# Expert 3 loaded into the homes of expert 1, expert 2's first slots in half megabytes, and VectorE's lift and norm reordered in the differential attention

## The diff under test

In the expert stage, expert 3 gets the same homes as expert 1 (`SPREAD = (1, 3)`); a semaphore counts the 11 pieces as TensorE uses them for expert 1, and the queue loads each again for expert 3 behind it, ahead of the slots 2 to 5 of expert 2. Experts 1 and 3 leave slots 0 and 1 out. Expert 2's slots 0 and 1 are loaded in eight transfers of half a megabyte, each as TensorE has used that quarter for expert 0, instead of two of 2 MB. GpSimd loads the next layer's cache and row parameters when the homes have been used the second time. On VectorE, lift (2, 0) goes ahead of the last copy of the differential attention, the weight sums move by one iteration, and the norm's two multiplications are done for one token tile at a time; TensorE's transposes wait tile by tile, over two banks. The diff, without the parts that only count semaphores and without the loop over the experts that TensorE unrolls in the first stage:

```diff
+SPREAD = (1, 3)
+HOMES = 11
...
+        first_freed = lsem("first_chunks_freed", 6)
+        homes_freed = lsem("homes_freed", HOMES * len(SPREAD))
...
-        bo_ready = lsem("branch_ready", 2)
+        bo_ready = lsem("branch_ready", 4)
...
-                    if isinstance(e, int) and e == 1 and s == 2:
+                    if isinstance(e, int) and e in SPREAD and s == 2:
                         sp.wait_ge(freed[s], base + before)
                         sp.dma_start(chunk(s, 3), w.rearrange("(p k) n -> k p n", k=4)[3]).then_inc(loaded[s], 16)
...
+                def homes_again(e):
+
+                    used = HOMES * (SPREAD.index(e) - 1)
+                    for n in range(8):
+                        sp.wait_ge(homes_freed, now(homes_freed, used + n + 1))
+                        quarter(n, e)
+                    rows3 = w_e3[li, e, 0:HALF, :].rearrange("(p k) n -> k p n", k=4)
+                    for k in range(2):
+                        sp.wait_ge(homes_freed, now(homes_freed, used + 9 + k))
+                        sp.dma_start(third[k], rows3[k]).then_inc(loaded[SLOTS_E + 2], 16)
+                    sp.wait_ge(homes_freed, now(homes_freed, used + HOMES))
+                    for h in range(2):
+                        sp.dma_start(third_halves[h], rows3[2][:, h * HALF:(h + 1) * HALF]).then_inc(loaded[SLOTS_E + 2], 16)
+
+                def first_again():
+
+                    for s in range(2):
+                        rows4 = w_e1[li, 2, s * HALF:(s + 1) * HALF, :].rearrange("(p k) n -> k p n", k=4)
+                        for k in range(4):
+                            if k < 3:
+                                sp.wait_ge(first_freed, now(first_freed, 3 * s + k + 1))
+                            else:
+                                sp.wait_ge(freed[s], li * PER[s] + USES[s] + 1)
+                            sp.dma_start(chunk(s, k), rows4[k]).then_inc(loaded[s], 16)
...
-                for e, slots in ((2, (0, 1)), (1, (2, 3, 4, 5)), (2, (2, 3, 4, 5))):
-                    for s in slots:
+                first_again()
+                for s in range(2, SLOTS_E):
+                    half(s, 1)
+                homes_again(3)
+                for e in (2, 3):
+                    for s in range(2, SLOTS_E):
                         half(s, e)
-                with sp.Fori(3, NE) as e:
+                with sp.Fori(4, NE) as e:
                     for s in range(SLOTS_E):
                         half(s, e)
...
-                pool.wait_ge(h3_ready, now(h3_ready, 3))
+                pool.wait_ge(homes_freed, now(homes_freed, HOMES * len(SPREAD)))
                 cached(li + 1)
                 head_rows(li + 1)
...
                 def turned(i):
-                    pe.wait_ge(bo_ready, now(bo_ready, 1 if i == 0 else 2))
                     src = sz if i == 0 else bo
-                    for c in range(2):
-                        b = bank(("boT", i, c))
-                        for t in range(NT):
-                            turn(b[:, t * P:(t + 1) * P], src[:, t, c * P:(c + 1) * P], signal=big if t == NT - 1 else None)
+                    if i == 0:
+                        pe.wait_ge(bo_ready, now(bo_ready, 1))
+                    bs = [bank(("boT", i, c)) for c in range(2)]
+                    for t in range(NT):
+                        if i:
+                            pe.wait_ge(bo_ready, now(bo_ready, 2 + t))
+                        for c in range(2):
+                            turn(bs[c][:, t * P:(t + 1) * P], src[:, t, c * P:(c + 1) * P], signal=big if t == NT - 1 else None)
...
                                 if h and k == 3 and s < SLOTS_E:
                                     sig = freed[s]
+                                elif h and k % 4 < 3 and direct and s0 == 0:
+                                    sig = first_freed
+                                elif h and k < KD - 1 and s >= SLOTS_E or h and k < 3 and spread:
+                                    sig = homes_freed
...
-                    up(banks[6], SLOTS_E if isinstance(e, int) and e == 1 else 0, h1_ready)
+                    up(banks[6], SLOTS_E if isinstance(e, int) and e in SPREAD else 0, h1_ready)
...
                     if n == 1:
                         lift(1, 2)
+                    if n == NIT + 1:
+                        lift(2, 0)
                     if n >= 2:
                         h, t = ITERS[n - 2]
                         settle()
...
-                    if 1 <= n <= 8:
-                        weight_sum(3, (n - 1) // 2, (n - 1) % 2)
+                    if 2 <= n <= 9:
+                        weight_sum(3, (n - 2) // 2, n % 2)
...
-                y = rsqrt(st[:, 5, 0:12], 12, HD, between=lambda: lift(2, 0))
+                y = rsqrt(st[:, 5, 0:12], 12, HD)
                 link(V.tensor_scalar(y, y, r_("onemlam"), None, ALU.mult))
-                b4 = bo[:, :, :].rearrange("p t (h n) -> p (t h) n", n=HD)
-                link(V.tensor_tensor(b4, b4, rep(y, 2, HD), ALU.mult))
-                V.tensor_tensor(b4, b4, rep(r_("gdout"), 1, 12), ALU.mult).then_inc(bo_ready, 1)
+                for t in range(NT):
+                    b4 = bo[:, t, :].rearrange("p (h n) -> p h n", n=HD)
+                    link(V.tensor_tensor(b4, b4, rep(y[:, 4 * t:4 * t + 4], 2, HD), ALU.mult))
+                    V.tensor_tensor(b4, b4, rep(r_("gdout"), 1, 4), ALU.mult).then_inc(bo_ready, 1)
                 lift(2, 1)
                 turned(3)
                 lift(2, 2)
```

More of the change, by code:

```diff
@@ L55, with turns_before @@
 SLOTS_E = 6
-PER = [USES[s] + NE - (s < 2) for s in range(SLOTS)] + [NE] * 2 + [1] * 2
-PERL = [LANDS[s] + 16 * (NE - (s < 2)) for s in range(SLOTS)] + [16 * NE] * 2
+SPREAD = (1, 3)
+HOMES = 11
+PER = [USES[s] + NE - (s < 2) * len(SPREAD) for s in range(SLOTS)] + [NE] * 2
+PERL = [LANDS[s] + 16 * NE + (s < 2) * (48 - 16 * len(SPREAD)) for s in range(SLOTS)] + [16 * NE] * 2
+def turns_before(s, e):
+    if s >= 2 or (isinstance(e, int) and e == 0):
+        return e
+    if isinstance(e, int):
+        return e - sum(1 for other in SPREAD if other < e)
+    return e - len(SPREAD)
 XTN = 6 * CE + 16
@@ L530, in half @@
                 def half(s, e):
[L532 to L535, removed]
+                    before = (USES[s] if s < SLOTS else 0) + turns_before(s, e)
                     if s >= SLOTS and isinstance(e, int) and e == 0:
@@ L562, in expert_weights, with quarter @@
                     half(s, 0)
-                def quarter(n):
+                def quarter(n, e=1):
                     s, k = n // 4, n % 4
-                    rows4 = w_e1[li, 1, s * HALF:(s + 1) * HALF, :].rearrange("(p k) n -> k p n", k=4)
+                    rows4 = w_e1[li, e, s * HALF:(s + 1) * HALF, :].rearrange("(p k) n -> k p n", k=4)
                     sp.dma_start(chunk(SLOTS_E + s, k), rows4[k]).then_inc(loaded[SLOTS_E + s], 16)
+                def homes_again(e):
[19 more added lines that the diff above has]
+                            sp.dma_start(chunk(s, k), rows4[k]).then_inc(loaded[s], 16)
                 rows3 = w_e3[li, 1, 0:HALF, :].rearrange("(p k) n -> k p n", k=4)
@@ L1412, in arrive @@
                         if s >= SLOTS_E:
-                            pe.wait_ge(loaded[s], (li + 1) * 64)
+                            pe.wait_ge(loaded[s], (li * len(SPREAD) + SPREAD.index(e) + 1) * 64)
                         elif s < 2:
-                            n = 1 if isinstance(e, int) and e == 0 else e
-                            pe.wait_ge(loaded[s], li * PERL[s] + LANDS[s] + 16 * n)
+                            later = 0 if isinstance(e, int) and e == 0 else 48
+                            pe.wait_ge(loaded[s], li * PERL[s] + LANDS[s] + 16 * (turns_before(s, e) + 1) + later)
                         else:
@@ L1422, in up @@
                         direct = isinstance(e, int) and e == 0
-                        spread = isinstance(e, int) and e == 1 and s0 == 2
+                        spread = isinstance(e, int) and e in SPREAD and s0 == 2
                         for k in range(KD):
@@ L1444, in up @@
                                    start=k == 0, stop=k == KD - 1, signal=sig)
-                        if s < SLOTS_E:
-                            owed.append(freed[s])
+                        owed.append(freed[s] if s < SLOTS_E else homes_freed)
                     if isinstance(e, int) and e == 0:
@@ L1484, in _ @@
                     if e0 == 0:
-                        one_expert(0)
-                        one_expert(1)
-                        e0 = 2
+                        for e in range(e1):
+                            one_expert(e)
+                        continue
                     with pe.Fori(e0, e1) as e:
```

## The program it belongs to

```python
yd = diff_attention(qd, kd_all, vd_all, lam)             # heads of 64 columns
yd = rmsnorm(yd, lp['g_dout']) * (1.0 - lam_init)
branches = jnp.stack([ya, yb, yc, yd], axis=2)           # each (tokens, 256)
up = jnp.einsum('bsnw,nwd->bsnd', branches, lp['w_br'])  # the "lift"
out = jnp.einsum('bsd,de->bse', jnp.sum(sigmoid(gate) * up, axis=2), lp['w_out'])
...
gval, idx = lax.top_k(jnp.swapaxes(aff, 1, 2), cap)      # each expert picks its tokens
xs = jax.vmap(lambda xb, ib: xb[ib])(x, idx)
hid = silu(jnp.einsum('becd,edf->becf', xs, w1)) * jnp.einsum('becd,edf->becf', xs, w3)
yo = jnp.einsum('becf,efd->becd', hid, w2) * gval[..., None]
```

## Baseline

| | |
|---|---|
| time, median of 3 runs | 1900.14 us (1895.03 to 1901.41) |
| the profiled execution's own time | 1900.23 us |
| its span in the profile | 1898.4 us |
| TensorE matmul busy | 1762.8 us (93%) |
| VectorE busy | 568.6 us (30%) |
| ScalarE busy | 365.9 us (19%) |
| moved by DMA | 532.89 MB, mean 281 GB/s |
| chain that ended last | PE 69%, DMA 25%, DVE 4%, ACT 1%, issue 1% |

### One profiled run, no edit

The page is one execution under the profiler, slowest core; times in us unless marked ns, Lnnn a source line. Parts: engine busy times, 40 slices in busy tenths (PEclk is TensorE's granted clock), DMA queues, the critical chain, the costliest instruction groups (busy, mean ns, idle before and its releaser), DMA issues.

```text
span 1898.4 us, 19359 instructions
## 1 busy us (share of the span) xinstructions
PE 1762.8 (93%) x7578; PEld 774.1 (41%) x7578; DVE 568.6 (30%) x1309; ACT 365.9 (19%) x936; POOL 49.3 (3%) x91
## 2 busy tenths in 40 slices
PE   5999999999899988998889999999998999889887
PEld 3564444444434322422245544444444343224222
DVE  1253455663311100110022634457632110101101
ACT  2232222322401000100023332223233010001000
POOL 2100300000000000000000000000000000000000
PEclk8999999999999999999999999999999999999999
DMA  9364323135699999999964451321358999999997
GB/s 381 111 258 178 118 91 110 23 111 238 248 388 430 430 430 429 430 430 430 427 270 181 182 221 72 112 89 24 131 225 331 381 430 429 430 430 429 431 430 309
DMA packets 66685, 532.89 MB, mean 281 GB/s; under 512 B 6880, under 2 KB 7008, under 8 KB 42816
## 3 DMA queue, kind: packets, MB, share of 16 engines
q1 hardware_dynamic: 63472, 527.59, 68.1%
q0 software_dynamic: 3152, 4.47, 0.7%
HBM read 529.16 MB, written 2.88 MB: 280 GB/s over the span
## 4 chain that ended last, share of the span: by engine, by line
PE 69%; DMA 25%; DVE 4%; ACT 1%; issue 1%; SPq 0%; ACTq 0%; DVEq 0%
PE bank L721 60%; DMA ring<-in_w_e 21%; PE bank_pair L721 5%; PE bank L730 3%; DMA ring<-in_w_ada 2%; DMA ring<-in_w_in 1%; DVE scr L2339 1%; DVE ring L2294 0%; ACT xn L1826 0%; DVE scr L2523 0%; DVE st L2389 0%; DVE x L2636 0%; ACT scr L1902 0%; DVE scr L2522 0%; ACT scr L1904 0%
## 5 line engine op out<-in xcount | busy, mean ns | idle before, releaser
L721 PE MATMUL bank<-ring,scr 128*64 128x512 f32 (+1 forms) x2152 | 530.5, 601 | 76.9 <-DMA ring<-in_w_e 66.7
L721 PE MATMUL bank<-ring,hT 128*128 128x512 f32 (+2 forms) x1136 | 464.0, 562 | 4.4 <-DMA ring<-in_w_in 4.4
L721 PEld LDWEIGHTS bank<-ring,scr 128*64 128x64 f32 (+1 forms) x2152 | 174.8, 143 | 417.6 <-issue 291.8
L721 PE MATMUL bank<-scr 128*64 128x512 f32 (+4 forms) x1612 | 304.5, 545 | 1.8 <-DVE scr L2625 1.8
L721 PEld LDWEIGHTS bank<-ring,hT 128*128 128x128 f32 x1136 | 212.7, 192 | 216.5 <-issue 206.8
L721 PEld LDWEIGHTS bank<-scr 128*64 128x64 f32 (+3 forms) x1612 | 108.0, 149 | 167.4 <-issue 156.8
L2621 DVE TENSOR_TENSOR scr<-scr,bank 128x512 f32<-128x512 f32 x32 | 22.0, 688 | 483.0 <-PE bank L721 483.0
L1914 ACT ACTIVATE scr<-bank 128x512 f32<-128x512 f32 x32 | 19.1, 597 | 448.6 <-PE bank L721 448.6
L730 PEld LDWEIGHTS bank<-cst,scr 128*128 128x128 f32 (+1 forms) x538 | 64.2, 159 | 98.0 <-issue 49.6
L730 PE MATMUL bank<-cst,scr 128*128 128x128 f32 (+1 forms) x538 | 90.5, 291 | 14.3 <-DVE scr L2450 7.0
L721 PE MATMUL bank<-ring 128*128 128x512 f32 x192 | 87.4, 598 | 0.0
(11 more groups left out here) (279 smaller groups left out, 1180.5 us busy)
## 6 DMA issues: line engine op xcount, KB each, us to landing
ring<-in_w_e SPq DMA_DIRECT2D x122, 2048.0 KB, 23.0
scr<-in_w_e SPq DMA_DIRECT2D x64, 2048.0 KB, 23.4
ring<-in_w_ada SPq DMA_DIRECT2D x24, 2048.0 KB, 9.9
ring<-in_w_in SPq DMA_DIRECT2D x20, 2048.0 KB, 8.1
ring<-in_w_out SPq DMA_DIRECT2D x4, 2048.0 KB, 7.5
ring<-in_w_in SPq DMA_DIRECT2D x4, 1552.0 KB, 13.4
ring<-in_w_in SPq DMA_DIRECT2D x4, 1536.0 KB, 13.1
ring<-in_w_br SPq DMA_DIRECT2D x4, 1024.0 KB, 7.5
```

The source lines that it names most:

```text
L721: ins = pe.matmul(out, lhsT, rhs, start=start, stop=stop, **kw)
```

## Timing with the edit

New time over old: 0.9931, so faster.

The changed kernel took 1883.99 us (median of 4 runs, 1883.92 to 1886.63) against 1900.02 us of the kernel before (median of 4, 1895.03 to 1901.41). The ratio is 0.9931, 95% interval 0.9912 to 0.9951: 13.1 us faster (9.3 to 16.7 us), where the forecast was 12.4 us and 1888 us.

The account below looks back on a forecast made before the run. Weight transfers were taken to set the end of each expert stage. Per layer 4.1 us from the queue and 2.1 us from the mixer make 6.2 us, 12.4 us in two: 1900.1 - 12.4 = 1887.7 us, predicted 1888 us, range 1881 to 1896.

Parts of the forecast that it names:

- the mixer: Differential attention: VectorE's reordered lift, norm by tiles and weight sums save 2.1 us per layer net, passed on whole to expert 0.
- the queue: Expert stage: earlier weight transfers remove 4.1 us of DMA idle time per layer, 1.8 us and 2.3 us.
- 1.35 us: Differential attention: lift (2, 0) in VectorE's wait and norm by tiles overlapping transposes start the next lift about 1.35 us earlier.
- the copy's delay of 0.7 us: Differential attention: lift (2, 0), moved into VectorE's wait for the last copy, delays that copy by about 0.7 us.
- 0.45 us: Mixer: one weight sum (1.22 us) leaves a stretch where VectorE leads; two later iterations may give 0.45 us back.
- TensorE's transposes overlap the norm by tiles: Mixer, after the last copy: transposes run during the tile-wise norm, part of starting the next lift about 1.35 us earlier.
- The early half megabytes: Start of expert 0: expert 2's first transfer starts some 4 us earlier, of which about 1.8 us per layer counts.
- The homes: Middle of expert 1: expert 3's 5.5 MB in freed homes fill the second DMA gap, 2.3 us per layer.
- the sentence that from 560 us the engines run full until the last weights: Layer 0's expert stage: the 16 DMA engines run full from about 560 us until the last weights land near 980 us.
- Expert 2's later slots land some 6 us ahead of their use, so TensorE does not wait: Expert stage: expert 2's later slots land some 6 us before use, so TensorE should not wait for them.
- The rival, half megabytes at 323 GB/s throughout, 1903 us: Expert stage: half-megabyte transfers run at 323 instead of 430 GB/s, costing 15.4 us, about 1903 us; chance of slower 0.05.

## Afterwards

### Why the prediction was right, with two terms off that cancelled

**The main cause.** The change gains 13.1 us (ratio 0.9931) in two parts. The new order in the differential attention alone gives 7.8 us (ratio 0.9959, interval 0.9944 to 0.9974), the transfers of the experts alone 5.7 us (ratio 0.9970, 0.9958 to 0.9983). The forecast had 4.2 us for the mixer and 8.2 us for the queue, both outside of these intervals, the queue's only just (4.9 to 10.6 us and 3.2 to 8.0 us). That its sum of 12.4 us came out, and 1884 us within its 1881 to 1896 us, is luck: the mixer was counted too small by 3.6 us and the queue too large by 2.5 us. What the mixer's term lacked is the half clock of TensorE behind its wait for the norm; what was too large in the queue's is, by a count from the windows, the early start of expert 2's first slots (about 0.6 us per layer where 1.8 us were forecast).

**The mixer's 2.1 us per layer: the waits were right, a term was missing.** The stretch from the last copy to the last lift, between the starts of the two instructions on VectorE, and the share of it that ran at half clock:

| kernel | layer 0, us | layer 1, us | half clock behind the norm |
|---|---|---|---|
| before | 23.18 | 24.26 | both layers (0.54 in 1353:1360) |
| only the transfers changed | 24.43 | 24.21 | both |
| before, wait filled with matmuls | 21.48 | 21.48 | none |
| changed | 19.67 | 21.37 | layer 1 |
| only the mixer changed | 19.68 | 21.37 | layer 1 |
| changed, norm in one piece | 19.17 | 19.16 | none |

The same stretch in layer 0 in the chain of waits, first the kernel before, then the changed one (start, length, what):

```profile
410.36 0.23 DVE scr L2437
...
418.07 15.45 PE bank L721 x32
...
433.54 0.70 DVE scr L2339
```

```profile
410.02 0.23 DVE scr L2486
...
415.66 14.02 PE bank L762 x32
...
429.69 0.70 DVE scr L2386
```

At full clock the new order takes 19.67 us and the old 21.48 us: 1.81 us, where the forecast had 1.35 us and the copy's delay of 0.7 us on top (2.05 us in this measure). The copy's delay was 0.63 us (in layer 1, 55.97 to 56.60 us on VectorE from the scaling in the second iteration to the last copy). Taking the weight sum out of the first iteration gave 1.13 us (9.53 to 8.40 us from the first copy of the loop to that scaling), and nothing beyond that delay went the other way later, where 0.45 us were expected to be given back. That is 1.13 - 0.63 + 1.81 = 2.3 us per layer, against 2.1. What the forecast left out is the clock: behind its wait of 3.48 us TensorE ran at half of it, which cost the old order another 24.0 - 21.5 = 2.5 us per layer (mean of the first two kernels in the table), and cost the new order with the norm by tiles 1.7 us in four of the eight layers in which it was profiled. Added up as an estimate, that is 2.3 + 2.5 - 1.7 / 2 = 3.95 us per layer, 7.9 us in two, against the 7.8 us measured. With seven unread matmuls in that wait, and nothing else, the kernel before became 5.3 us faster (ratio 0.9972), so this term is shown and not only read from a trace. The chain of waits in the kernel before had it in plain sight, as transposes of 1.54 us in layer 1 that take 0.88 us in layer 0, and as 15.45 us for 32 matmuls that take 14.02 us at full clock.

**"TensorE's transposes overlap the norm by tiles": so they do, and it earns nothing.** With the norm in one piece the stretch was 0.5 us shorter and the kernel not slower (ratio 0.9919 against 0.9931). The gain in this place is lift (2, 0) in VectorE's wait: 2.3 us between the old order with its wait filled and the new one with the norm in one piece (21.48 to 19.17 us, both at full clock).

**The early half megabytes, 1.8 us per layer: mis-sized.** The first transfer did start 1.7 us behind expert 0 instead of 5.4 us. But the queue waited again at once for slots 2 to 4, as the forecast said, and the pieces moved 303 GB/s in the stretch. With them alone, without the homes' second load, the kernel was 8.7 us faster than before, 0.9 us more than with the mixer alone; with whole slots and the homes the ratio was 0.9939 against 0.9931. The intervals of these ratios are some 3.7 us wide to either side, so the size goes by a count: over the 60 us behind the start of expert 0, the half megabytes save about 0.6 us per layer (what moved is 11.0 and 11.9 us short of 430 GB/s in the two layers, against 11.4 and 12.7 in the kernel before). The Trainium skill's page "Perfetto Trace Analysis", section "DMA Optimizations", says that splitting transfers may let some start sooner and so end the whole sooner where the DMA engines are mostly idle; here the start came sooner, and the end did not follow, because the next wait of the same queue stood where it had stood.

**The homes, 2.3 us per layer: more won, and part of it lost again.** They closed the gap in the middle of expert 1 (DMA share 0.75 to 1.00 in 530:540 of layer 0), and with whole slots the first 60 us were 6.7 and 7.8 us short of 430 GB/s instead of 11.4 and 12.7: 4.8 us per layer. What failed is the sentence that from 560 us the engines run full until the last weights. They did before; now the queue has got so far ahead that it meets TensorE again when the second group of experts begins. Layer 1 of the changed kernel, SyncE's queue first, then TensorE, then the windows (granted clock, DMA share and GB/s at the end of the line):

```profile
1522.54 3.77 SPq L562 DMA_DIRECT2D scr<-in_w_e  x2
1541.63 11.52 SPq L562 DMA_DIRECT2D ring<-in_w_e  x4
```

```profile
1525.86 8.21 PE L762 MATMUL bank<-scr,xn 128*128 128x96 f32 x48
1536.08 15.65 PE L762 MATMUL bank<-ring,scr 128*64 128x512 f32 x64 [2.01 <-ACT scr L1959]
```

```profile
1538.00:1540.00 2.00, 0.51 0.97 418
1540.00:1542.00 2.00, 1.00 0.63 270
1542.00:1544.00 2.00, 1.00 0.92 164
1544.00:1546.00 2.00, 1.00 0.87 369
```

The last slot's transfer is issued by 1526.3 us; TensorE gathers the tokens of experts 4 to 9 until 1534 us and starts expert 4 at 1536.1 us, and only when slot 0 is free, at 1541.6 us, does the queue issue again, 15.3 us later, with the DMA engines down to 164 GB/s. In the 20 us around it 379 GB/s moved, where the kernel before had 428: 2.3 us. With the transfers changed alone 3.0 us were given back at this place. TensorE's half clock in 1536:1540 makes this pause longer but is not its cause: with the norm in one piece it ran there at full clock, the pause was 13.6 us, and the queue still fell to 197 GB/s. In the four kernels that load the homes twice (all of the change, the transfers alone, whole slots, the norm in one piece), the engines are 0.5 to 4.0 us short of 430 GB/s between 60 and 140 us behind the start of expert 0; in the kernels that do not, 0.1 us at most. With whole slots the 140 us are 19.4 us short in both layers together, where the kernel before has 24.1: as an estimate (24.1 - 19.4) / 2 = 2.3 us per layer, the forecast's size, but by more won and some of it lost.

**"Expert 2's later slots land some 6 us ahead of their use, so TensorE does not wait": it waited.** In layer 0 of the changed kernel TensorE stood 0.88 us for a slot of expert 2:

```profile
559.21 3.65 PE L762 MATMUL bank<-ring,scr 128*64 128x512 f32 x16 [0.88 <-DMA ring<-in_w_e]
```

The other kernels that load the homes twice have such waits of 0.4 to 1.2 us; those that load them once have none in the first 110 us of the expert stage. The forecast put the homes' second load ahead of these slots and counted nothing for it; the queue moved 442 GB/s in 558:560, so no idle time of the DMA engines came of it there.

**The rival, half megabytes at 323 GB/s throughout, 1903 us, did not come.** Its 323 GB/s were read from 490:500 of the kernel before, where the DMA share was 0.89 and so the engines were not always at work. While each transfer of that size waited for TensorE to free its quarter, the queue moved 236 to 324 GB/s in 502:508 of the changed kernel. The homes' pieces waited for TensorE too, but were issued from 524.89 us on behind 4 MB that were still under way, and 406 GB/s moved in 530:540.

**What stays open.** Between the last lift and the early part of expert 0, where the change leaves TensorE's order as it was, each layer of the kernel before lost 3.4 us of clock, and those of the changed kernel 1.7 and 0 us; but the kernel with the mixer alone lost 3.4 us there in layer 1 as well. So that part of the difference between these two profiles, and of the distance between the medians (16.0 us) and the ratio (13.1 us), goes with the execution and is not credited to the change; no run separates it. The runs of the kernel before beside the experiments point the same way: those with a mean granted clock of 0.991 or more took 1890.6 to 1894.3 us, those with 0.987 or less 1896.0 to 1901.9 us. Why the clock fell in one execution and not in another is not shown.

### What to carry to other kernels

When a wait of the matmul engine is priced, read the granted clock of the microseconds behind it as well: here the wait's consequence (2.5 us) was larger than the part of the wait that the change removed (1.8 us). More buffer ahead of a stream is worth only what the next full buffer leaves of it: follow the queue to the next place where it must wait for the same consumer before counting a gap as closed.

### What was not expected of the hardware

A wait of 3.48 us on TensorE was followed by half clock in every layer of the two kernels that have it, for 3.4 us in one and about 7 us in three; the record falls only as work resumes (1.00 in 417:418, where the transposes began at 417.19 us, and 0.56 in 418:421). Shorter waits went either way: 1.39 us ahead of 353.37 us in layer 0 of the kernel before was followed by a clock of 0.58 in 353:356, while the same wait in layer 1 was not; three short waits (0.8, 0.3 and 0.36 us) between transposes were followed by it in one of two layers of the changed kernel, and one of 1.78 us in neither layer of the kernel with the norm in one piece. The length of a wait alone did not decide it in these runs.
